# Output norm: the gate multiply goes to GpSimd first, VectorE writes the row last, and the output projection starts on eight tiles

**Trace summary.** One profiled execution on the slowest core, in us unless ns is written; L12 is line 12 of the kernel. 1 busy time (PEld: TensorE's weight loads), 2 busy tenths in 40 slices (PEclk: granted clock), 3 DMA queues, 4 the chain that ended last, 5 costly groups with the idle time before them and its releaser, 6 DMA issues.

```text
span 2178.2 us, 35906 instructions; the slowest of 8 cores (2151.4 to 2178.2 us)
## 1 busy us (share of the span) xinstructions
PE 2028.1 (93%) x13504; PEld 1240.4 (57%) x13572; DVE 901.1 (41%) x1340; ACT 489.1 (22%) x910; POOL 371.8 (17%) x349
## 2 busy tenths in 40 slices
PE   5999999997799989887979999999999999999997
PEld 2454444443355445566756666666666666666666
DVE  5153454267676231334662424242424232323336
ACT  3222310234432101544531120201010101010114
POOL 0000521016223011225664700000000000000000
PEclk9999999999899999987999999999999999999999
DMA  9998629747746796354418492727272727263403
GB/s 226 219 228 253 182 79 151 129 98 165 153 64 107 121 159 137 90 132 128 136 40 164 116 154 34 117 40 116 39 117 40 117 40 107 49 97 59 78 20 158
DMA packets 102983, 253.58 MB, mean 116 GB/s; under 512 B 41904, under 2 KB 49984, under 8 KB 94864
## 3 DMA queue, kind: packets, MB, share of 16 engines
q0 software_dynamic: 29040, 136.39, 40.6%
q1 hardware_dynamic: 73488, 114.84, 17.3%
q10 hardware_dynamic: 288, 0.05, 0.0%
HBM read 349.01 MB, written 38.63 MB: 178 GB/s over the span
## 4 chain that ended last, share of the span: by engine, by line
PE 73%; DMA 9%; DVE 6%; issue 4%; ACT 3%; SPq 3%; POOL 1%; DVEq 0%; ACTq 0%; POOLq 0%; another core or an unknown queue 0%
PE ps L1017 21%; PE ps L1041 21%; PE ps L633 11%; PE ps L641 7%; PE ps L982 5%; PE ps L931 2%; SPq L1986 2%; DMA xs_x<-xo 2%; DMA vscr<-vt_p 2%; DMA xt_y<-xr 2%; DMA xt_x<-xr 2%; PE ps L769 1%; DVE lan_p L1503 1%; DMA Wt_n<-wflat 1%; PE ps L745 1%
## 5 line engine op out<-in xcount | busy, mean ns | idle before, releaser
L1041 PE MATMUL ps<-HT_m,wd_m 128*128 128x348 bf16 (+3 forms) x3072 | 453.7, 310 | 0.3 <-ACT HT_m L1308 0.3
L1017 PE MATMUL ps<-A_n,wu_m 128*128 128x348 bf16 (+1 forms) x3072 | 452.9, 310 | 0.0
L1017 PEld LDWEIGHTS ps<-A_n,wu_m 128*128 128x128 bf16 x3072 | 300.2, 98 | 151.2
L1041 PEld LDWEIGHTS ps<-HT_m,wd_m 128*128 128x128 bf16 x3072 | 299.9, 98 | 151.6 <-issue 0.6
L1702 DVE TENSOR_TENSOR x1T_o<-x1T_o,ps 128x348 f32<-128x348 f32 (+3 forms) x384 | 196.1, 515 | 238.8 <-PE ps L1041 238.8
L633 PE MATMUL ps<-A_n,Wt_n 128*128 128x348 bf16 (+2 forms) x1528 | 271.1, 336 | 5.7 <-ACT koutx_k L1146 3.1
L1308 ACT ACTIVATE HT_m<-rl_o 128x348 bf16<-128x348 f32 (+1 forms) x192 | 94.2, 491 | 744.1 <-DVE rl_o L1682 744.1
L1682 DVE SCALAR_TENSOR_TENSOR rl_o<-ps,rBo_n 128x348 f32<-128x348 f32 (+1 forms) x192 | 99.5, 519 | 349.5 <-PE ps L1017 343.6
L641 PE MATMUL ps<-Wt_n,A_n 128*128 128x512 bf16 (+1 forms) x986 | 228.7, 389 | 7.2 <-DMA Wt_n<-wflat 3.3
L633 PEld LDWEIGHTS ps<-A_n,Wt_n 128*128 128x128 bf16 x1536 | 150.9, 100 | 112.0 <-issue 12.7
L641 PEld LDWEIGHTS ps<-Wt_n,A_n 128*128 128x128 bf16 (+1 forms) x1008 | 97.7, 99 | 126.7 <-issue 20.0
(11 more groups left out here) (247 smaller groups left out, 1913.3 us busy)
## 6 DMA issues: line engine op xcount, KB each, us to landing
wu_m<-wu_flat POOLq DMA_DIRECT2D x16, 2048.0 KB, 17.6
wd_m<-w_down POOLq DMA_DIRECT2D x16, 2048.0 KB, 28.9
Wt_n<-wflat POOLq DMA_DIRECT2D x26, 1024.0 KB, 16.9
xc_n<-xT SPq DMA_DIRECT2D x28, 512.0 KB, 8.1
xs_x<-xT SPq DMA_DIRECT2D x17, 512.0 KB, 10.5
xt_x<-xr POOLq DMA_DIRECT2D x11, 768.0 KB, 18.5
xres_o<-xo SPq DMA_DIRECT2D x16, 520.0 KB, 6.3
wo_o<-wo_flat POOLq DMA_DIRECT2D x8, 1024.0 KB, 12.1
```

The costliest lines, as they stand in the source:

```text
L1017: ins = e.o.matmul(ps[:, 0:n], lhsT=ub[:, kc, fc * 128:(fc + 1) * 128], rhs=A[:, kc, c0:c0 + n], start=kc == 0, stop=kc == 15)
L1041: ins = e.o.matmul(ps[:, 0:n], lhsT=wd[g % 2][:, fc, dc * 128:(dc + 1) * 128], rhs=HT[g % 2][:, fc, c0:c0 + n], start=f8 == 0, stop=f8 == 7)
```

**Old kernel.**

- median of 3 runs: 2173.07 us
- profiled execution: 2179.82 us
- its span, slowest of 8 cores: 2178.2 us (cores: 2151.4 to 2178.2 us)
- mean granted TensorE clock: 0.970
- TensorE matmul busy: 2028.1 us, 93%
- VectorE busy: 901.1 us, 41%
- ScalarE busy: 489.1 us, 22%
- GpSimd busy: 371.8 us, 17%
- chain that ended last: TensorE 73%, DMA 9%, VectorE 6%, issue 4%, ScalarE 3%, SyncE's queue 3%, GpSimd 1%

**Task.**

```python
def layer_output(x, gla_o, gg, att_o, gla_norm_w, att_out_norm_w, w_out, ffn_norm_w, w_up, w_down):
    gla_part = rmsnorm(gla_o, gla_norm_w) * jax.nn.silu(gg.astype(jnp.float32)).reshape(B, T, N_GLA_HEADS, GLA_DV)
    ...
    att_part = rmsnorm(att_o.reshape(B, T, ATT_WIDTH), att_out_norm_w).astype(x.dtype)
    x = x + jnp.concatenate([gla_part, att_part], axis=-1) @ w_out
    h = rmsnorm(x, ffn_norm_w)
    return x + jnp.square(jax.nn.relu(h @ w_up)) @ w_down
```

**Modification.** The order of the two multiplies is turned round. GpSimd now multiplies `o_h` by the gate as soon as the squares are taken (new step `om`), in place, and VectorE multiplies by weight and root and writes the row of `AT` (`on`). The steps of heads 2 and 3 are moved to other units. In the output projection the first half (rows 0 to 7) is done for eight tiles where it was six, and the second half goes row by row over the eight tiles where it went tile by tile. The sum of squares of the attention branch comes after five tiles where it came after four. ScalarE's two copies in `samp` change places.

```diff
--- before.py
+++ after.py
@@ -216,6 +216,11 @@
                 done += 1
         ticks.append(t)
     return ticks + [[("sf1",)], [("sf2",)], [("sf3",)]]
+
+
+
+LATE_NORMS = {2: [("nsq", 2)], 4: [("om", 2, 0)], 7: [("om", 2, 1)], 9: [("norm", 2)], 11: [("on", 2, 0)], 12: [("nsq", 3), ("on", 2, 1)],
+              14: [("om", 3, 0)], 17: [("om", 3, 1)], 19: [("norm", 3)], 21: [("on", 3, 0)], 22: [("on", 3, 1)]}
 
 
 def schedule():
@@ -345,19 +350,14 @@
         go[15 * pair + 4] += [("sk", 2 * pair + 1)]
         go[15 * pair + 8] += [("samp", 2 * pair)]
         go[min(15 * pair + 9, 23)] += [("samp", 2 * pair + 1)]
-    go[9] += [("nsq", 0)]
-    go[11] += [("norm", 0), ("on", 0, 0), ("on", 0, 1), ("nsq", 1)]
+    go[9] += [("nsq", 0), ("om", 0, 0), ("om", 0, 1)]
+    go[11] += [("norm", 0), ("on", 0, 0), ("on", 0, 1), ("nsq", 1), ("om", 1, 0), ("om", 1, 1)]
     go[13] += [("norm", 1), ("on", 1, 0), ("on", 1, 1)]
     st += [("ring", 8)] + [x for u in go for x in u]
     st += [("ring", 4)]
     for u in range(8 * NB + 3):
         st.append(("at", u))
-        if u in (13, 20):
-            st.append(("nsq", 2 + (u == 20)))
-        if u in (15, 23):
-            st.append(("norm", 2 + (u == 23)))
-        if u in (16, 18, 24, 26):
-            st.append(("on", 2 + (u > 20), u // 2 % 2))
+        st += LATE_NORMS.get(u, [])
     return st
 
 
@@ -985,18 +985,19 @@
     def pe_wout(e):
         units = [(dc, p) for dc in range(16) for p in range(3)]
         PS.ring, PS.i = list(range(8)), 0
-        for n, (dc, p) in enumerate(units[:6]):
-            if n == 4:
+        for n, (dc, p) in enumerate(units[:8]):
+            if n == 5:
                 pe_att_ssq(e)
             PS.take(e, ("wo", dc, p), S["x1"].at(dc, p))
             pe_wout_part(e, dc, p, range(8))
-        for n, (dc, p) in enumerate(units):
-            if n < 6:
-                ins = pe_wout_part(e, dc, p, range(8, 16))
-            else:
-                PS.take(e, ("wo", dc, p), S["x1"].at(dc, p))
-                ins = pe_wout_part(e, dc, p, range(16))
-            ins.then_inc(*S["full"].hit("wo", dc, p))
+        for ac in range(8, 16):
+            for dc, p in units[:8]:
+                ins = pe_wout_part(e, dc, p, [ac])
+                if ac == 15:
+                    ins.then_inc(*S["full"].hit("wo", dc, p))
+        for dc, p in units[8:]:
+            PS.take(e, ("wo", dc, p), S["x1"].at(dc, p))
+            pe_wout_part(e, dc, p, range(16)).then_inc(*S["full"].hit("wo", dc, p))
 
     def pe_ffn_ssq(e):
         e.wait_ge(*S["facc"].at(15))
@@ -1101,7 +1102,7 @@
         for p, (c0, n) in enumerate(PARTS_OWN):
             e.wait_ge(*S["full"].at("hn", h, p))
             if h:
-                e.wait_ge(*S["on"].at(h - 1, 1))
+                e.wait_ge(*S["AT"].at(h - 1, 1))
             e.o.activation(out=sgate[:, c0:c0 + n], in_=PS.f32("hn", h, p)[:, 0:n], func=AF.Ln, scale=1.0 / 256, bias=epsb[:, 0:1]).then_inc(*S["hr"].hit("ln", h, p))
         e.wait_ge(*S["hr"].at("ln", h, 2))
         e.o.activation(out=sgate[:], in_=sgate[:], func=AF.Exp, scale=-0.5).then_inc(*S["hr"].hit(h))
@@ -1253,12 +1254,12 @@
                            func=AF.Copy).then_inc(*S["oh"].hit(h, ti))
         elif kind == "samp":
             h, = k
-            e.wait_ge(*S["full"].at("sO", h))
-            e.o.activation(out=o_h[h % 2][:, :, 1024:1040], in_=PS.f32("sO", h)[:, 0:32].rearrange("p (a b) -> p a b", a=2), func=AF.Copy).then_inc(*S["soc"].hit(h))
             e.wait_ge(*S["full"].at("sT", h))
             if h:
                 e.wait_ge(*S["full"].at("sS", h - 1, 1))
             e.o.activation(out=skhT[:], in_=PS.bf("sT", h)[0:16, 0:512], func=AF.Copy).then_inc(*S["skhT"].hit(h))
+            e.wait_ge(*S["full"].at("sO", h))
+            e.o.activation(out=o_h[h % 2][:, :, 1024:1040], in_=PS.f32("sO", h)[:, 0:32].rearrange("p (a b) -> p a b", a=2), func=AF.Copy).then_inc(*S["soc"].hit(h))
         elif kind == "nsq":
             act_norm_squares(e, *k)
         elif kind == "norm":
@@ -1616,8 +1617,9 @@
         elif kind == "on":
             h, vh = k
             e.wait_ge(*S["hr"].at(h))
-            e.o.scalar_tensor_tensor(out=o_h[h % 2][:, vh, :], in0=o_h[h % 2][:, vh, :], scalar=nw[:, NW_GLA + vh:NW_GLA + vh + 1],
-                                     in1=sgate[:], op0=ALU.mult, op1=ALU.mult).then_inc(*S["on"].hit(h, vh))
+            e.wait_ge(*S["om"].at(h, vh))
+            e.o.scalar_tensor_tensor(out=AT[:, 2 * h + vh, :], in0=o_h[h % 2][:, vh, :], scalar=nw[:, NW_GLA + vh:NW_GLA + vh + 1],
+                                     in1=sgate[:], op0=ALU.mult, op1=ALU.mult).then_inc(*S["AT"].hit(h, vh))
         elif kind == "at":
             u, = k
             if u == 0:
@@ -1842,12 +1844,12 @@
             e.o.tensor_copy(out=Sb[:], in_=Sf[:]).then_inc(*S["Sb0"].hit())
         elif kind == "sk":
             pool_samp(e, *k)
-        elif kind == "on":
+        elif kind == "om":
             h, vh = k
-            e.wait_ge(*S["on"].at(h, vh))
+            e.wait_ge(*S["hr"].at("sq", h, vh))
             for p in range(3):
                 e.wait_ge(*S["gg"].at(h, vh, p))
-            e.o.tensor_mul(out=AT[:, 2 * h + vh, :], in0=AT[:, 2 * h + vh, :], in1=o_h[h % 2][:, vh, :]).then_inc(*S["AT"].hit(h, vh))
+            e.o.tensor_mul(out=o_h[h % 2][:, vh, :], in0=o_h[h % 2][:, vh, :], in1=AT[:, 2 * h + vh, :]).then_inc(*S["om"].hit(h, vh))
         elif kind == "at":
             u, = k
             if u == 0:
```

**Outcome.** Faster: a run takes 1.1% less time than it did.

With the change the kernel takes 2151.31 us (median of 4 runs; before 2173.1 us in the same comparison): the ratio is 0.9893, 95% interval 0.9878 to 0.9909, so about 1.1% faster, or some 23 us. One of the four executions after ran with one die at a lower clock (2437.3 us); such executions count in the medians of this text but in no ratio and no mean over executions, and without this one the median is 2149.5 us. The profiled execution took 2149.5 us, its slowest core 2147.9 us, the eight cores 2123.1 to 2147.9 us.

What follows compares the result with a forecast made beforehand. The prediction took TensorE to bound the kernel, with waits to be saved in two places: 10 us in attention and 8 us in the projection, 18 us in sum, giving 2155 us, range 2144 to 2166.

Steps and rivals of the forecast that it cites:

- What is saved reaches the end: Behind attention and projection: the MLP keeps TensorE busy, so the saving should reach the end almost whole.
- Attention: Stretch with the norms of heads 2 and 3: 10 of 23 us excess TensorE time were estimated to go.
- GpSimd would wait for no product: Attention: GpSimd multiplies early without waiting for VectorE's product, where it had stood idle 5.08 us.
- it is little loaded there: Attention: GpSimd's multiplies move early, to where it was said to have little work; no separate size given.
- The DMA wait stays: Attention, stretch with the late norms: one 3.45 us wait is for a DMA and was to remain.
- Nothing in the stage before attention: Stage before attention: next to no gain expected, as VectorE still waits there for ScalarE's root.
- Projection, 8 us: Start of the projection: 72 more matmuls done early, worth 11 us, less some 3 us for the last rows' matmuls.
- The way to the slower side: First two heads: inserted norm work delays exponentials and masks, idling TensorE; about 2180 us, chance of slower 0.04.

**Why the prediction came out right, and what in it was off.**

The forecast was 2155 us, from 10 us in the attention and 8 us in the projection; 2151.31 us was measured, from 15.5 us and 9.8 us in the stretches of the traces.

**The main cause.** The gain is two savings of TensorE's time, and they add up. The larger, 15.5 us in the attention, is this: GpSimd stood in front of its multiply, waiting for VectorE's product of heads 2 and 3 (5.08 us at one place of the trace before), with its masks of the attention's exponentials queued behind it, and TensorE waited for those masks: 13.4 us in the attention before, 2.9 us after. The run that moved GpSimd's multiply alone, so that the product was there when it came, brought these waits to 3.8 us, the attention from 165.5 to 156.7 us and the kernel to 2164.19 us (ratio 0.9955), with everything else of the norm in its old place and order. GpSimd runs its instructions in their order, as core 2 of the trace before shows (L1069 is ScalarE's exponential, L1377 the mask):

```profile
981.59 1.07 ACT L1069 ACTIVATE et_a<-ps 128x512 f32<-128x512 f32 x2
...
987.76 1.60 POOL L1377 TENSOR_TENSOR ptl_a<-et_a,amask_a 128x512 bf16<-128x512 f32 x1
```

The second of these exponentials, which the mask reads, was done at 982.66 us. But the multiply stood ahead of the mask. It began at 985.63 us, when VectorE's product had come, and the mask straight behind it at 987.76 us, 5.1 us after its input; TensorE resumed at 989.51 us after 4.40 us of idle time. The Trainium skill, page "TensorE: Matmul & The Clock Gate", section "Architectural detail: the array is 16× 32×32, not 1× 128×128", says of the engines' queues that "GPSIMD is per-Q7 strict FIFO" (first in, first out, for each of its cores); the trace agrees.

The rest came by two further steps. With the order of the multiplies turned round in place of GpSimd's moved, the attention took 153.8 us. With the order turned round and the steps moved to other units as well it took 149.5 us, and there TensorE's waits for VectorE fell from 11.2 to 6.7 us.

The smaller saving, 9.8 us in the projection, is matmuls drawn into the time in which the norm is multiplied into the last rows: when VectorE had written the last of its five rows, TensorE had done 55 of the projection's 768 matmuls before, and some 111 after. With this part of the change alone the projection fell from 127.2 to 117.3 us and the kernel took 2165.64 us (ratio 0.9963); row by row with six tiles and not eight it fell to 121.9 us.

**What is saved reaches the end.** Right: behind the projection all eight kernels took 933.4 to 933.6 us.

**Attention.** I had taken 23 us as the excess of the stretch with the late norms over the rate of the next one, and guessed that 10 of them would go. The mechanism was right and this term was mis-sized: it is 15.5 us. That the guess came as near as it did was in part luck, as no row said how much of the 23 us would stay. The traces split the 15.5 us: TensorE's idle time fell by 10.8 us and its busy time by 4.7 us, the latter with the same matmuls, as the granted clock rose from 0.891 to 0.949. I had priced the waits and hardly the clock that comes back with them: at 989.5 us before, after the 4.40 us wait, four matmuls took 1.01 us, which take 0.60 us at full clock (so at 983.11 us of the same trace). That GpSimd would wait for no product held: all four late multiplies stand without idle time before them. That it is little loaded there was so before (7.38 us busy in the first 21 us of the attention) and less so with the multiplies in (11.86 us of the first 21, 15.84 of the next 20). But I had put the gain down to the two changes together. Turning the order alone gave 11.7 us, moving the steps alone 12.8 us, both 16.0 us: either is enough for most of it.

**The DMA wait stays.** It hardly counted: 2.4 us in the mean before, 0.8 us after, and 1.1 and 3.1 us in the two runs that left the attention as it was, so the runs can't tell whether the change moves it.

**Nothing in the stage before attention.** No gain shows there, as forecast; whether it lost a little is open, see the last part of this section. The timeline after, core 0 (VectorE's product of head 1, and TensorE behind it):

```profile
914.10 2.51 DVE L1621 SCALAR_TENSOR_TENSOR AT_n<-o_h_g,nw_c,sgate_g 128x1040 bf16<-128x1040 f32 x2 [5.90 <-ACT sgate_g L1108]
...
919.74 0.26 PE L693 MATMUL ps<-xa_r,gv_g 128*128 128x128 bf16 x1 [4.74 <-ACT Sb_r L1247]
```

VectorE waits 5.90 us for ScalarE's root where it was 5.83 us, and TensorE 4.74 us where it was 4.55 us (core 2 of before).

**Projection, 8 us.** I had added it up from 72 more matmuls done by soon after the last row, 11 us, less 3 us for those that come after that row. It is 9.8 us, and the count holds but for one small slip and one term left out. VectorE's rows take 11.60 us where it was 11.58 us, and from the first matmul to the end of the last row it is 20.8 us in both traces, so the rows are no sooner. From that end to the start of the last matmul it is 106.1 us before (1244.8 less 1138.66, core 2) and 96.5 us after (1214.4 less 1117.93, core 0). At full clock 683 matmuls take 100 us, as the last window below shows. Of the second half I had counted 8 as done before; 7 were, and the eighth began at 1138.80 us, which makes 0.1 us. By my count 712 were left before, or 104.2 us, and 640 after, or 93.7 us: 10.5 us, for which I had 11. What is over is 2.8 us after, the last rows' matmuls, for which I had 3, and 1.9 us before, which I had not: TensorE came out of its waits at about half clock. Windows of the kernel before, core 2 (us, busy us of PE, PEld, DVE, ACT, POOL, clock, DMA):

```profile
1129.80:1135.80 6.00, 1.65 (x4) 0.41 (x4) 6.00 (x3) 0.00 (x0) 6.00 (x3) 0.64 0.43 89
...
1135.80:1141.80 6.00, 3.74 (x13) 1.85 (x14) 3.50 (x4) 0.00 (x0) 1.79 (x2) 0.51 0.00 0
...
1147.80:1247.80 100.00, 100.00 (x683) 66.49 (x682) 37.63 (x57) 15.38 (x15) 62.17 (x50) 1.00 0.68 144
```

and the windows of the kernel after at the same distance from the projection's first matmul, core 0:

```profile
1109.10:1115.10 6.00, 4.85 (x32) 2.97 (x32) 6.00 (x3) 0.00 (x0) 6.00 (x3) 1.00 0.30 55
1115.10:1121.10 6.00, 4.37 (x31) 2.75 (x30) 4.14 (x6) 0.00 (x0) 1.23 (x2) 1.00 0.02 3
```

Before, TensorE did 4 and 13 matmuls in these 12 us at 0.64 and 0.51, which is near the lower of its two levels, 1.2 of 2.4 GHz; after, it does 32 and 31, and the clock stays at 1.00 in both windows. The same page of the Trainium skill, "TensorE: Matmul & The Clock Gate", section "What's actually happening", states that the default is the throttled clock and that activity releases it; these windows agree.

**The way to the slower side**, that the inserted work would delay exponentials and masks in the first heads, exists and is small: TensorE's waits for ScalarE rose from 1.4 to 4.9 us in the mean of the cores (one of 2.51 us on core 0, for an exponential). The 10.5 us fewer of GpSimd's waits are three times that.

**What stays open.** The two stretches make 25.3 us, and the kernel gained less: 23 us by the ratio of 0.9893. With the norm's part alone it is 16.0 us in the stretch and 13.5 by the ratio, with the projection's part alone 9.9 and 8.0. That the time is the slowest core's is not the reason. The mean span of the eight cores was 2159.8 us over 17 executions of the kernel before, from 2157.2 to 2165.3 us, and 2138.1 us over 3 of the kernel after, from 2135.7 to 2140.1 us: 21.7 us less. What is left of these means in front of the attention, when the stretches of the tables are taken off, is 933.8 us before and 937.3 us after. The four runs with the code of before in that part leave 934.3 to 935.7 us, and the two others with the code of after 935.0 and 935.6 us. So the missing 3.5 us lie most likely in front of the attention. Whether they are scatter or a cost of the changed norms of heads 0 and 1 or of ScalarE's swapped copies isn't shown.

**What to carry to other kernels.**

An engine that serves two chains runs them in one queue: a helper step that waits for another engine holds up whatever stands behind it, so put such a step where its input is surely there, or turn the operations round so that it needs only what is long done. Look for it as an idle time in front of a cheap instruction followed by a wait of the engine that sets the time. Where inputs become ready one by one, take them in that order over as many open accumulators as there are banks: it fills the gaps between them. In both places shorter gaps also kept TensorE's clock up, which here was worth 4.7 of 15.5 us and 1.9 of 9.8 us.

**What the runs showed of the hardware.**

Short waits of TensorE cost more than they last. In the attention 10.8 us less of idle time came with 4.7 us less of busy time, at clocks of 0.891 and 0.949.

A VectorE instruction with two inputs in SBUF may stand still for the rest of a GpSimd instruction. In the trace before, core 2, GpSimd's multiply ran from 985.63 to 987.80 us, and VectorE's mask beside it was this:

```profile
985.96 2.38 DVE L1377 TENSOR_TENSOR ptl_a<-et_a,amask_a 128x512 bf16<-128x512 f32 x1 [0.66 <-ACT et_a L1069]
```

Such a mask takes 0.69 us at 982.27 us, while GpSimd stood idle. Here it took 2.38 us, until 988.34, so that it ended 0.54 us after the multiply. The Trainium skill, page "SBUF — State Buffer", section "SBUF: two separate sides", calls the port pair that VectorE and GpSimd share an exclusive lock: for a VectorE instruction with two SBUF inputs and a GpSimd instruction that reads SBUF, whichever starts first holds it for its whole length; the trace agrees. The change doesn't lift this: the masks of VectorE took 954 ns in the mean before and 1046 ns after, and the gain was made all the same.

GpSimd's multiply costs about the same with a 4-byte output (the median of eight is 2.19 us after) as with a 2-byte one (2.17 us before), and VectorE's product too (1.30 us both).
